# RWKV chunk chain and GLA output: all 64-row products of a group ahead of all 128-row products on TensorE

**Trace summary.** How to read it: one execution, slowest core, us unless ns; L and a number is a source line. 1 busy time by engine, 2 the same in 40 slices (tenths; PEclk the granted TensorE clock), 3 DMA queues, 4 the chain that set the end, 5 groups by cost and what they waited for, 6 DMA issues and landing times. The chain is left out here.

```text
span 2448.2 us, 32373 instructions
## 1 busy us (share of the span) xinstructions
PE 2186.0 (89%) x13264; PEld 1915.7 (78%) x13264; DVE 655.8 (27%) x1044; ACT 364.5 (15%) x678; POOL 161.0 (7%) x178
## 2 busy tenths in 40 slices
PE   6997889877899999999899877868999999999667
PEld 5876777746788888887688655758999999999656
DVE  4286332353200000003531376240000000000053
ACT  1552111110000000001122111011111111111011
POOL 0011101141300000000000200020000000000010
PEclk9998877778999999999999866968999999999878
DMA  4211000011742222222222210016777788877520
GB/s 149 69 52 43 1 1 1 1 36 47 289 177 72 73 80 84 82 65 67 82 78 69 84 52 20 18 70 227 263 255 262 262 275 277 270 252 261 196 96 35
DMA packets 74179, 293.39 MB, mean 120 GB/s; under 512 B 8577, under 2 KB 9729, under 8 KB 72817
## 3 DMA queue, kind: packets, MB, share of 16 engines
q1 hardware_dynamic: 63504, 254.95, 31.1%
q0 software_dynamic: 8256, 29.64, 3.2%
q10 hardware_dynamic: 2336, 7.62, 0.9%
HBM read 254.87 MB, written 37.31 MB: 119 GB/s over the span
## 5 line engine op out<-in xcount | busy, mean ns | idle before, releaser
L193 PE MATMUL ps<-normed,ring 128*128 128x260 f32 (+1 forms) x3424 | 765.0, 386 | 16.7 <-DVE normed L236 16.7
L193 PEld LDWEIGHTS ps<-normed,ring 128*128 128x128 f32 (+1 forms) x3424 | 653.9, 191 | 124.3 <-issue 22.7
L2170 PE MATMUL ps<-proj,ring 128*128 128x144 f32 x3168 | 392.6, 287 | 6.3 <-DMA ring<-in_w_moe_gu 6.3
L2170 PEld LDWEIGHTS ps<-proj,ring 128*128 128x128 f32 x3168 | 390.7, 191 | 6.8 <-issue 6.7
L2186 PE MATMUL ps<-wide,ring 128*128 128x144 f32 x1584 | 202.8, 288 | 0.0
L2186 PEld LDWEIGHTS ps<-wide,ring 128*128 128x128 f32 x1584 | 196.0, 190 | 0.9
L193 PE MATMUL ps<-proj,ring 128*128 128x260 f32 x640 | 151.5, 398 | 18.2 <-PEq L873 8.4
L193 PEld LDWEIGHTS ps<-proj,ring 128*128 128x128 f32 x640 | 127.1, 199 | 40.7 <-issue 14.0
L193 PE MATMUL ps<-wide,ring 128*128 128x260 f32 x704 | 154.6, 383 | 0.9 <-DVE wide L1182 0.9
L193 PEld LDWEIGHTS ps<-wide,ring 128*128 128x128 f32 x704 | 133.9, 190 | 21.5 <-DVE wide L1182 1.3
L2234 DVE TENSOR_TENSOR wide<-temps,ps 128x144 f32<-128x144 f32 x99 | 30.2, 305 | 397.9 <-PE ps L2170 397.9
(11 more groups left out here) (449 smaller groups left out, 1881.0 us busy)
## 6 DMA issues: line engine op xcount, KB each, us to landing
ring<-in_w_moe_gu SPq DMA_DIRECT2D x198, 512.0 KB, 4.4
ring<-in_w_moe_dn SPq DMA_DIRECT2D x72, 704.0 KB, 5.7
ring<-in_w_gu SPq DMA_DIRECT2D x44, 512.0 KB, 3.5
ring<-in_w_in_cd SPq DMA_DIRECT2D x25, 512.0 KB, 3.5
ring<-in_w_in_ab SPq DMA_DIRECT2D x22, 512.0 KB, 3.5
ring<-in_w_dn SPq DMA_DIRECT2D x16, 704.0 KB, 4.0
ring<-in_w_ple SPq DMA_DIRECT2D x16, 640.0 KB, 3.9
x_slots<-zeros POOLq DMA_DIRECT2D x19, 512.0 KB, 21.1
```

The costliest lines, as they stand in the source:

```text
L193: mm = pe.matmul(dst[0:width, a:a + HALF], slab[:, k * width:(k + 1) * width], x[:, a:a + HALF], start=first and k == 0, stop=last and k = ...
L2170: mm = pe.matmul(hid_psum(m, s), slot(Q_MOE + 2 * m + s)[:, f * P:(f + 1) * P], XG[:, f * W:(f + 1) * W], start=f == 0, stop=f == KD - 1)
```

**Old kernel.**

| | us |
|---|---|
| median of three runs | 2452.95 |
| the profiled execution | 2449.99 |
| its span | 2448.2 |
| around the span | 1.8 |
| TensorE matmul busy, share of the span | 2186.0, 89% |
| weight loads | 1915.7, 78% |
| VectorE / ScalarE / GpSimd busy | 655.8 / 364.5 / 161.0 |

**Reference program.**

```python
def step(S, inp):                     # rwkv7, per token and head
    r_t, k_t, v_t, d_t, kk_t, a_t = inp
    S = (S * d_t[:, :, None, :]
         - jnp.einsum('bhvk,bhk->bhv', S, kk_t)[..., None] * (kk_t * a_t)[:, :, None, :]
         + v_t[..., None] * k_t[:, :, None, :])
    return S, jnp.einsum('bhvk,bhk->bhv', S, r_t)
...
def step(S, inp):                     # gla_scan, per chunk of 32 tokens
    q_c, k_c, v_c, la_c = inp
    b = jnp.cumsum(la_c, axis=1)
    qe = q_c * jnp.exp(b)
    att = jnp.where(causal, jnp.einsum('bihd,bjhd->bhij', qe, k_c * jnp.exp(-b)), 0.0)
    o = jnp.einsum('bhij,bjhv->bihv', att, v_c) + jnp.einsum('bihd,bhdv->bihv', qe, S)
    ...
```

**Change tried.** In q (each half) and in y, TensorE first does the 64-row products of all heads of the group and then the 128-row products of all heads. In the GLA output it does the four 128-row products of a head first and then its 30 small ones. The number of products, their operands and the waits stay as they are. Several sums are then open in one bank of PSUM at the same time, and only the first product of each row of heads into the bank carries `start=True` (in q and y the one with the lowest t, in GLA the one with c = 0).

```diff
                         for half in range(2):
                             if c:
                                 w(pe, "z_read", 2 * c - 1 + half)
-                            for t in (2 * half, 2 * half + 1):
-                                for hh in range(2):
-                                    dst = qz_psum(half, hh, t)
-                                    if c:
-                                        pe.matmul(dst, rk(t, c, RKAP, hh), z[64 * hh:64 * hh + 64, t, :], start=True, stop=False)
-                                    mm = pe.matmul(dst, AM[:, cc, hh, t, 64:P], PV[:, hh, cc, t, :],
-                                                   start=c == 0, stop=True)
+                            heads = [(t, hh) for t in (2 * half, 2 * half + 1) for hh in range(2)]
+                            for t, hh in heads if c else ():
+                                pe.matmul(qz_psum(half, hh, t), rk(t, c, RKAP, hh), z[64 * hh:64 * hh + 64, t, :],
+                                          start=t == 2 * half, stop=False, skip_group_check=True)
+                            for t, hh in heads:
+                                mm = pe.matmul(qz_psum(half, hh, t), AM[:, cc, hh, t, 64:P], PV[:, hh, cc, t, :],
+                                               start=c == 0, stop=True, skip_group_check=True)
                             g["q_mm"].on(mm)
...
                         if c:
                             w(pe, "y_read", c)
-                        for t in range(4):
-                            for hh in range(2):
-                                dst = ps[3][64 * hh:64 * hh + 64, 64 * t:64 * t + 64]
-                                if c:
-                                    pe.matmul(dst, z[64 * hh:64 * hh + 64, t, :], rk(t, c, RR, hh), start=True, stop=False)
-                                mm = pe.matmul(dst, PV[:, hh, cc, t, :], AM[:, cc, hh, t, 0:64],
-                                               start=c == 0, stop=True)
+                        heads = [(t, hh, ps[3][64 * hh:64 * hh + 64, 64 * t:64 * t + 64]) for t in range(4) for hh in range(2)]
+                        for t, hh, dst in heads if c else ():
+                            pe.matmul(dst, z[64 * hh:64 * hh + 64, t, :], rk(t, c, RR, hh), start=t == 0, stop=False,
+                                      skip_group_check=True)
+                        for t, hh, dst in heads:
+                            mm = pe.matmul(dst, PV[:, hh, cc, t, :], AM[:, cc, hh, t, 0:64], start=c == 0, stop=True,
+                                           skip_group_check=True)
                         g["y_mm"].on(mm)
...
+                    dst = bank(O_BANK[h])
                     for c in range(NC):
-                        dst = bank(O_BANK[h])
                         pe.matmul(dst[:, c * P:(c + 1) * P], VT[:, c, h, :], ATT(h)[:, c * P:(c + 1) * P],
-                                  start=True, stop=False)
-                        for s in range(4 * c, 4 * c + 4):
-                            for half in range(2 if s else 0):
-                                e = slice(64 * half, 64 * half + 64)
-                                mm = pe.matmul(dst[e, 32 * s:32 * s + 32], GS[r, t, s - 1, e], qt(t)[r, 32 * s:32 * s + 32],
-                                               start=False, stop=s % 4 == 3)
+                                  start=c == 0, stop=False, skip_group_check=True)
+                    for s in range(1, 16):
+                        for half in range(2):
+                            e = slice(64 * half, 64 * half + 64)
+                            mm = pe.matmul(dst[e, 32 * s:32 * s + 32], GS[r, t, s - 1, e], qt(t)[r, 32 * s:32 * s + 32],
+                                           start=False, stop=True, skip_group_check=True)
                     o_mm.on(mm)
```

**Effect.** The kernel now needs 3.0% less time.

The changed kernel takes **2380.44 us** (median of 4 runs, 2378.53 to 2381.63) where the kernel before takes 2453.73 beside it (4 runs, 2451.09 to 2455.77): a ratio of 0.9701, 95% interval 0.9684 to 0.9718. The forecast was 2379, range 2369 to 2407. The profiled execution took 2378.53 us, its span is 71.5 us shorter (2448.2 to 2376.7).

What follows compares the result with a forecast made beforehand. TensorE was taken to bound the chains, late at each change between 64-row and 128-row products. Chains 62.5, restarts 2.4 and GLA output 7.6 sum to 72.5 us off the profiled 2449.99 or median 2452.95: 2379 us, range 2369 to 2407.

Steps and rivals of the forecast that it cites:

- What bounds: In the chains TensorE is busy almost throughout, the others nearly idle; each microsecond it saves comes off the span.
- the chains: Four chains with q and y grouped take 36.3 us at the full clock, 62.5 less than 98.8.
- The price of a change of form: In q and y, switching between 64-row and 128-row products costs 0.205 us more than a step of 0.026.
- The clock: TensorE's clock stays full through the changed chains, since 96 instructions in 4.78 us are 2.6 times the alternation's rate.
- The waits: y covers q's wait for VectorE's new state, else some tenths per chunk; p's wait for the copy stays 0.21 us.
- Restarts: Behind three chains L671's 32 instructions take half of 1.97 us, 0.8 us less each: 2.4 us, bounds 0 and 5.
- GLA output: The block ends 7.6 us earlier, on VectorE's last scaling; 5.3 us with half the clock in heads 2 and 3.
- 128 columns, double the 64-column step: In GLA's L1746 runs, each further product was taken at 0.107 us at half the clock.
- The clock did not fall: Denies the rival that the clock still falls in the chains: 48.4 us less, 2403; chance 0.16.
- Open sums: Rival in q and y: with four or eight sums open, products wait for predecessors, 0.30 us each; 2508, slower; chance 0.03.
- 128-row loads are hidden: Denies the rival that loads of 128-row runs are not hidden: 21 us of the gain lost, 2400; chance 0.06.
- the late step does not belong to the sum: Denies the rival that a sum's two products bring the late step wherever they stand: no gain, 2452; chance 0.02.

Runs made afterwards that it cites:

- kernel with sums apart: Against the kernel before: each sum's 128-row product issued two heads behind its 64-row product, forms still alternating, GLA grouped; 2416.64 us, ratio 0.9850.
- q joined: Against the changed kernel: y does its 128-row products first, and both halves of q share one 64-row run, then the 128-row products; 2376.14 us.

**Why the prediction was right, point by point.**

**What bounds.** TensorE alone set the chains' length, and what it saved came off the span: 63.6 us in the chains, 62.5 forecast. That the two are so close is in part luck, since the chains of before differ by 4.4 us between two traces (98.8 and 103.2) with the moment at which the clock falls.

**The price of a change of form** (0.205 us more than a step of 0.026) held in use, though it was put together wrongly. The 0.026 is a mean over two halves of the array that work side by side; within a half a step is 0.058. So a run of eight took 0.38, not 0.41, and leaving out a change saves 0.1 to 0.14, not 0.2. A chunk came to 4.64 us, not 4.78. The late step itself is what the Trainium skill, TensorEngine Tiling (Array Packing), section Tiling Modes, lists as a key property: a switch between tiling modes drains TensorE. The kernel with sums apart agrees, 0.26 us for each product of a changed form; the page gives no price.

**The clock.** Forecast full, and full it was. How much of the gain is the clock? With the order of before and a full clock throughout, the chains would take, by an estimate from the steps, 7 x (2 x 16 x 0.257 + 1.89) + 2.8 = 73.6 us. So about 25 us of the 63.6 are the clock and 38 the changes of form. The first chain shows the changes of form almost alone: before, its clock fell only in the last 1.4 of its 10.98 us, and it now takes 5.28. The clock stayed up in every kernel that grouped four heads or more in q and y. It fell again in each kernel that left a part of them alternating, though not in every chain, and, by the mean clock, in three of five runs with groups of two heads. What it is in the alternation that lowers the clock these runs do not tell.

**The waits.** q never waited for VectorE's new state; p's wait for the copy is 0.22 us in the first chain, as before. One of the runs (q joined) shows how near the next bound is: with another 0.2 us off, p waits for VectorE in each chunk.

**Restarts:** 2.4 us forecast, 5.2 measured, just over the bound of 5. L671's 0.8 us came three times (the forecast's wording, half of 1.97 us, would have been 0.98). The other 2.8 lie behind L700, where the clock rose sooner after the change. I had left that at nothing since no row showed it, and it cannot be credited to the change: the kernel with only GLA grouped, whose chains end at half the clock, has stretches 2.8 us shorter than before as well.

**GLA output:** 7.6 us forecast, 6.15 measured. The step that failed is "128 columns, double the 64-column step": the forecast took 0.107 us at half the clock and 0.052 at full, and measured were (2.01 - 0.72) / 6 = 0.215 and (1.09 - 0.42) / 6 = 0.112. A full-width product uses both halves of the array at once, so it takes double the step *within a half* (0.058 us at full), four times the mean of 0.026 from which I went. Head 0 came to 5.35 us, not 4.43. That the block would then end on VectorE's scaling, behind TensorE, was right.

**The rivals.** The clock did not fall. Open sums are not slow: q and y hold four or eight open, at 0.03 us a step. 128-row loads are hidden: L760's 16 take as long as L757's (0.62 and 0.61). By one line of the Trainium skill, TensorE: Matmul & The Clock Gate, section The mechanism, loads overlap matmuls in flight only where the row group differs; the traces here disagree, since 128-row runs keep pace with 64-row ones, and 260 columns with a full load each take two cycles a column and nothing more. The same section's first paragraph also lets a load into the background weight buffer go ahead, which these rows do not contradict. And the late step does not belong to the sum.

The sum was 72.5 us and came to 75.0 by these places (chains 1.1 more, restarts 2.8 more, GLA output 1.4 less), less 3.5 lost where nothing moved. That the total is closer than its terms is luck.

**What to carry to other kernels.**

Where small products of different row counts feed the same sums, issue all of one form and then all of the other, as many to a run as the banks hold open, and let neighbouring stages meet in the same form; alternate within a run between the two column halves of the array. Do it for the whole stretch: with one part still alternating, the clock fell for the parts beside it too. A busy share near 100% tells nothing of this; divide the time from start to start by the instructions, and look for one form that costs the same alone as in pairs.

**What the runs showed of the hardware.**

- A change between 64-row and 128-row products (fp32, 64 columns) costs about 0.14 us at 2.4 GHz over the instructions' own time; a single product between two changes takes 0.26 us at 2.4 and 0.40 at 1.2 GHz.
- The two column halves of the array work side by side, for 128-row products too: 7 ns from one half's start to the other's, about 58 ns between starts in one half for 64 fp32 columns. Two products in opposite halves take 0.26 us, as one does.
- An fp32 instruction takes about two cycles a column: 0.112 us for 128 columns and 0.219 for 260 at the clock of 1.00, 0.215 for 128 at 0.50.
- The busy share does not tell the granted clock: before, TensorE counted as busy for 28.54 of the second chain's 29.13 us, and the clock's mean was 0.56; after, for 9.02 of 9.92 us, and it stayed at 1.00.
- When the clock falls differs from one execution of the same code to another: in the first chain 3.6 us in (only GLA grouped) or 9.6 us in (before), which alone is 2.9 us of the chain.
